# Values of a recurrence and two retentions projected as token tiles ahead of three attention stages, instead of as guest panels that are transposed

## The chip, the cores and the metric

One core of one Trainium2 chip runs the whole program. The metric is the device time of one execution in microseconds. The engines are PE (matmuls), DVE (vector), ACT (scalar), POOL (GpSimd) and SP, which issues the weight loads.

## The reference

Two transformer blocks run one after the other on 512 tokens of width 1024, in float32. The first block (depth 1) has three branches: A is chunked attention with relative positions, B a gated linear recurrence (values `b_i`, gate `b_g`), C latent attention; a gated merge and a feed-forward net follow. The second block has two layers. Each has forgetting attention F and a retention R side by side, then an output projection, a convolutional feed-forward net and a gated embedding. All projections read the same normed input. What matters here:

```
proj = h @ w_in            # a_q a_k a_v b_q b_f b_i b_g ...      first block
y_a  = attention(a_q, a_k, a_v);  y_b = recurrence(b_q, b_f, b_i, b_g)
proj = u @ w_in            # fq fk fv f_logit rq rk rv rg         second block, twice
fox  = forgetting_attention(fq, fk, fv, f_logit)
ret  = silu(rg) * head_group_norm(retention(rotary(rq), rotary(rk), rv))
```

The recurrence is computed chunk by chunk as `scores @ values`, the retention as `(decay * q k^T) @ values`. Both products need the values with tokens on the partitions.

## The kernel before

Weights stream in panels of 128x1024 (512 KB), numbered in one sequence over the whole program (N_A, N_B, N_MA, ... and for each layer N_BLOCK1 + O_F, O_R, O_O). SP loads a panel into one of two slots of `raw`; ACT casts it to float32r (`high`, L845); POOL subtracts for the remainder `w_lo` (`low`, L2051); PE multiplies high and low parts in three matmuls per tile (`products`, L306 to L308), with 24 matmuls a panel; DVE evacuates. Each engine works its own queue in program order. Casts run LOOK = 2 panels ahead of the matmuls.

A panel gives features on partitions (weights stationary, 512 tokens streaming). The values of A and F are the exception: `value_tiles` takes four panels as one group, holds the activations stationary and streams the weights, so that tokens lie on partitions. It runs 96 matmuls over the four banks of `acc`, and DVE scales each bank by a column of 1/rms (`value_tiles` on DVE).

A and F attention go by pairs of heads (`softmax_pair`, on PE, ACT and DVE). A pair has steps qt = 0 to 3 (query tile) and two closing ones: PE computes scores, DVE the row maxima, ACT the exponentials, DVE the normalisation, PE transposes the probabilities, ACT copies them, PE multiplies with the values two steps later. In the gaps PE runs guest pieces: one piece is one of the 8 contraction tiles of a panel, three matmuls. The order is written out by hand: `SHARES8` gives the pieces of each step, 6, 7, 7, 6, 6, in all 32 pieces or four panels a pair. In A the guests are the recurrence's f, q, values and gate; in F the retention's q, k, values and gate (`guest_panels`, evacuated by `guest` or `projected` on DVE). Between these DVE and ACT also compute the recurrence's gates (`gates_b`) and the rotation of the retention's q and k (`turned`, after four small DMAs that swap halves).

The last A pair also carries the scans of the first recurrence pair on DVE (`scan_b`, `key_256_b`, `chunks_b`). The recurrence (`pair_b`) then starts each pair by transposing the four value tiles on PE (`transpose_values`, L343) into the bank `pt`; DVE copies them to `vcur` (`copy_values`). In the retention `values_r` transposes into bank 0 of `acc`, and DVE's `decayed` reads them from there: it subtracts the mean over the 64 values of each head (L1931, L1933), since the head norm removes it anyway, and then multiplies eight score tiles with the decay (L1941). Scores of key tiles (0, 1) and (2, 3) alternate with the outputs of the pair before. Before the retention PE waits until all guest panels are evacuated.

## Time and profile before

| | |
|---|---|
| median of 3 runs | 2325.79 us (2325.03 to 2326.75) |
| span of the profiled execution | 2323.9 us |
| PE matmul row busy | 2298.8 us, 99% |
| DVE, ACT, POOL busy | 47%, 37%, 51% |
| weight loads, queue q1 | 196.87 MB |

The profiled execution is one execution; its span is taken from the first to the last instruction and lies 1.9 us below the median of the runs. The page gives no other time for it. Times in the rows are us from the start of the span.

### The profile page before, as it was taken

How to read it: one execution, taken by the hardware profiler on the slowest of the kernel's cores; microseconds unless marked ns; L12 is line 12 of the kernel's file. 1: busy time of each engine (PE TensorE's matmuls, PEld its weight loads, DVE VectorE, ACT ScalarE, POOL GpSimd, SP SyncE). 2: the span in 40 equal slices, each digit the busy share in tenths (PEclk: the TensorE clock that was granted, in tenths of full speed). 3: DMA queues.
4: the chain of work that ended last, by engine and by line, in shares of the span. 5: the costliest groups of instructions: out<-in, count | busy, mean ns of one | idle time of the engine just before them, and what ended most of it. 6: DMA issues, size and time to landing. Idle time of an engine off the chain costs nothing.

```text
span 2323.9 us, 34938 instructions
## 1 busy us (share of the span) xinstructions
PE 2298.8 (99%) x11446; PEld 1833.9 (79%) x11446; DVE 1090.5 (47%) x1866; ACT 857.0 (37%) x1313; POOL 1180.2 (51%) x1554
## 2 busy tenths in 40 slices
PE   8999999999999999999999999999999999999998
PEld 6777777778888888877788888888777788888886
DVE  5468865444312314536755243354346755242444
ACT  4354454454322224323343222245333343222254
POOL 5346653345555455544345555456534256556563
PEclk9999999999999999999999999999999999999999
DMA  4221121124223222333323323223333222323232
GB/s 168 86 91 51 56 64 64 55 86 130 91 100 109 81 99 91 104 135 100 100 67 106 103 88 108 82 86 109 104 127 91 83 91 99 109 90 104 84 93 82
DMA packets 66859, 218.90 MB, mean 94 GB/s; under 512 B 8241, under 2 KB 8625, under 8 KB 66753
## 3 DMA queue, kind: packets, MB, share of 16 engines
q1 hardware_dynamic: 57888, 196.87, 25.4%
q10 hardware_dynamic: 8864, 20.62, 2.8%
q8 instruction: 66, 1.08, 0.2%
q14 instruction: 41, 0.33, 0.0%
HBM read 211.14 MB, written 2.13 MB: 92 GB/s over the span
## 4 chain that ended last, share of the span: by engine, by line
issue 43%; POOL 39%; PE 14%; DVE 2%; POOLq 1%; ACT 1%; DMA 1%; DVEq 0%; ACTq 0%; SPq 0%
POOL w_lo L2051 38%; PE acc L306 4%; PE acc L308 4%; PE acc L307 4%; POOLq L2098 1%; PE sc L508 1%; PE po L459 0%; PE po L643 0%; PE sc L643 0%; POOLq L2047 0%; DMA raw<-in_w_ple_gate 0%; DMA x<-in_x 0%; POOLq L2059 0%; DVE x_queries L1624 0%; PE po L551 0%
## 5 line engine op out<-in xcount | busy, mean ns | idle before, releaser
L2051 POOL TENSOR_TENSOR w_lo<-raw,w_hi 128x256 fp32r<-128x256 f32 x1486 | 1132.1, 794 | 1076.2 <-ACT w_hi L845 1072.7
L306 PE MATMUL acc<-act_hi,w_hi 128*128 128x512 f32 x1696 | 673.9, 397 | 9.0 <-DVE act_lo L1385 8.0
L308 PE MATMUL acc<-act_hi,w_lo 128*128 128x512 f32 x1696 | 662.5, 391 | 0.0
L307 PE MATMUL acc<-act_lo,w_hi 128*128 128x512 f32 x1696 | 661.9, 390 | 0.0
L845 ACT CAST w_hi<-raw 128x1024 fp32r<-128x1024 f32 (+1 forms) x388 | 390.7, 1017 | 401.5 <-PE acc L308 230.4
L306 PE MATMUL acc<-y_hi,w_hi 128*128 128x512 f32 x1068 | 422.0, 395 | 0.0
L308 PE MATMUL acc<-y_hi,w_lo 128*128 128x512 f32 x1068 | 416.3, 390 | 0.0
L307 PE MATMUL acc<-y_lo,w_hi 128*128 128x512 f32 x1068 | 416.0, 390 | 0.0
L306 PEld LDWEIGHTS acc<-act_hi,w_hi 128*128 128x128 f32 x1696 | 319.4, 188 | 79.2 <-issue 9.6
L308 PEld LDWEIGHTS acc<-act_hi,w_lo 128*128 128x128 f32 x1696 | 319.2, 188 | 67.5
L307 PEld LDWEIGHTS acc<-act_lo,w_hi 128*128 128x128 f32 x1696 | 319.7, 188 | 65.6 <-issue 1.9
L306 PEld LDWEIGHTS acc<-y_hi,w_hi 128*128 128x128 f32 x1068 | 200.7, 188 | 43.5 <-issue 2.2
L308 PEld LDWEIGHTS acc<-y_hi,w_lo 128*128 128x128 f32 x1068 | 200.5, 188 | 42.1
L307 PEld LDWEIGHTS acc<-y_lo,w_hi 128*128 128x128 f32 x1068 | 200.7, 188 | 41.3 <-issue 1.0
L1361 DVE TENSOR_TENSOR x<-x,acc 128x512 f32 x104 | 71.4, 686 | 299.7 <-PE acc L308 299.3
L872 ACT CAST y_hi<-probs 128x512 f32 (+1 forms) x76 | 47.2, 621 | 218.6 <-DVE probs L1804 138.0
L1260 ACT ACTIVATE probs_t<-probs_t 128x512 f32<-128x512 f32 x44 | 27.8, 632 | 245.0 <-DVE probs_t L1983 245.0
L926 ACT ACTIVATE probs<-sc,cols 128x128 f32<-128x128 f32 (+3 forms) x128 | 66.9, 528 | 90.0 <-DVE cols L1450 73.4
L1374 DVE TENSOR_TENSOR y_lo<-probs,y_hi 128x512 f32 x76 | 52.9, 697 | 68.1 <-ACT y_hi L872 68.1
L1975 DVE TENSOR_TENSOR padded<-acc,rstd 128x512 f32<-128x512 f32 x44 | 30.5, 692 | 115.1 <-PE acc L308 113.7
L1385 DVE SCALAR_TENSOR_TENSOR act_lo<-x,params,act_hi (+1 forms) x56 | 48.2, 868 | 60.8 <-ACT act_hi L890 60.8
L890 ACT ACTIVATE act_hi<-x,params (+1 forms) x56 | 40.0, 722 | 92.9 <-DVEq L1363 91.0
(336 smaller groups left out, 2174.5 us busy)
## 6 DMA issues: line engine op xcount, KB each, us to landing
raw<-in_w_ffn_wide SPq DMA_DIRECT2D x120, 512.0 KB, 3.2
raw<-in_w_in SPq DMA_DIRECT2D x102, 512.0 KB, 3.2
raw<-in_w_rest SPq DMA_DIRECT2D x72, 512.0 KB, 3.2
raw<-in_w_gate SPq DMA_DIRECT2D x24, 512.0 KB, 3.2
raw<-in_w_ple_gate SPq DMA_DIRECT2D x16, 512.0 KB, 3.2
raw<-in_w_branch SPq DMA_DIRECT2D x24, 256.0 KB, 2.6
raw<-in_w_ffn_narrow SPq DMA_DIRECT2D x16, 384.0 KB, 3.0
swap<-wab ACTq DMA_DIRECT2D x64, 64.0 KB, 2.0
```

The costliest lines, as they stand in the source:

```text
L306: nc.tensor.matmul(dst, w[0], src[0], start=start, stop=False)
L307: nc.tensor.matmul(dst, w[0], src[1], start=False, stop=False)
L308: return nc.tensor.matmul(dst, w[1], src[0], start=False, stop=stop)
L845: nc.scalar.copy(w_hi[:, number % 4, 0:width], raw[:, number % 2, 0:width]).then_inc(hi_done, 1)
L872: nc.scalar.copy(dst, src).then_inc(S(name + "_hi"), 1)
L890: nc.scalar.activation(dst[0][:, dst[2] + k, :], x[:, k, :], ACT.Copy, scale=par(gains, i0 + k)).then_inc(S("norm_hi"), 1)
L926: nc.scalar.activation(probs[:, u % 2, 0:kw], sc[:, u % 2, 0:kw], ACT.Exp, bias=neg_max[u % 2], scale=scale, accum_out=prob_sum[u % 2]).th ...
L1361: v.tensor_tensor(x[:, i, :], x[:, i, :], acc[:, slot, :], ALU.add).then_inc(acc_free, 1)
L1374: v.tensor_tensor(lo, src, hi, ALU.subtract).then_inc(S(name + "_split"), 1)
L1385: v.scalar_tensor_tensor(lo, x[:, k, :], par(gains, i0 + k), hi, ALU.mult, ALU.subtract).then_inc(S("norm_split"), 1)
L1975: v.tensor_tensor(padded[:, 2:T + 2], acc[:, slot, :], rstd[:, :], ALU.mult).then_inc(acc_free, 1)
L2051: last = nc.gpsimd.tensor_tensor(w_lo[:, slot, cut], raw[:, slot % 2, cut], w_hi[:, slot, cut], ALU.subtract)
```

## The change

The four value panels of the recurrence and of each retention leave the pairs. They become a second value group right behind the first one: `value_tiles` is called twice, once into `wv` and once into `values_early` or `values_late`, ahead of the pairs. A pair keeps three guest panels, 24 pieces, `SHARES_V` = 6, 5, 5, 4, 4. The transposes, `copy_values` and their semaphores go; `linear_outputs` of the recurrence and `decayed` of the retention read the token tiles directly, `decayed` in two halves, one for each head. The guests now rotate over the banks (n % 4), so the A pairs are written out four times on ACT and DVE instead of looping three times. ACT casts four panels ahead of the pairs and three in each. The panels are laid out on the host in the new order.

```diff
-N_A, N_B, N_MA, N_C, N_UP, N_MB, N_MC, N_O, N_FF = 0, 12, 28, 44, 48, 52, 68, 84, 92
+N_A, N_BV, N_B, N_MA, N_C, N_UP, N_MB, N_MC, N_O, N_FF = 0, 12, 16, 28, 44, 48, 52, 68, 84, 92
...
-O_FL, O_F, O_R, O_O = 0, 1, 13, 29
+O_FL, O_F, O_RV, O_R, O_O = 0, 1, 13, 17, 29
...
-    decay_tile = [wb[:, 2:4, :]] + [alias(f"decay{p}", "act_lo", [P, 2, T], skip=(p - 1) * 2 * T * 4) for p in range(1, PAIRS)]
+    decay_tile = [wb[:, 2:4, :]] + [alias(f"decay{p}", "act_lo", [P, 2, T], skip=2 * p * T * 4) for p in range(1, PAIRS)]
...
-    values_early = alias("values_early", "y_hi", [P, PAIRS, T], skip=4 * T * 4)
-    values_hi = alias("values_hi", "act_hi", [P, 3, T], skip=5 * T * 4)
-    values_lo = alias("values_lo", "act_lo", [P, T], skip=6 * T * 4)
+    values_early = alias("values_early", "y_hi", [P, TT, T], skip=4 * T * 4)
+    values_late = alias("values_late", "act_hi", [P, TT, T], skip=5 * T * 4)
+    values_r = [values_early, values_late]
...
-            def transpose_values(name, pair, bank, src):
-
-                for t in range(TT):
-                    last = nc.tensor.transpose(bank[:, t * P:(t + 1) * P], src[:, t * P:(t + 1) * P], c["ident"])
-                last.then_inc(S(name + "_vt"), 1)
...
-            SHARES8 = ((6,), (3, 4), (3, 4), (3, 3), (3, 3))
+            SHARES_V = ((6,), (3, 2), (3, 2), (2, 2), (2, 2))
...
                     for jt in range(it + 1):
                         for hh in range(2):
                             rows = slice(HD * hh, HD * hh + HD)
-                            last = nc.tensor.matmul(po[rows, it * P:(it + 1) * P], vcur[:, jt, rows],
+                            at = pair * P + HD * hh
+                            last = nc.tensor.matmul(po[rows, it * P:(it + 1) * P], values[:, jt, at:at + HD],
                                                     piece(hh, jt, it), start=jt == 0, stop=jt == it)
                 last.then_inc(S(name + "_pv"), 1)
...
             value_tiles(0, N_A + 8, act_in, 0)
+            value_tiles(0, N_BV, act_in, 0)
             pe.wait_ge(acc_free, N_A + 8 + 4)
             for p in range(PAIRS):
-                softmax_pair(p, scores_a(p), guest_panels(p * 4 + N_B, N_B), SHARES8, acc_free, N_A + 12 + 4)
+                softmax_pair(p, scores_a(p), guest_panels(p * 3 + N_B, p * 3 + N_B), SHARES_V, acc_free, N_A + 12 + 4)
...
-                transpose_values("b", p, pt, values_early[:, p, :])
...
-                        pe.wait_ge(S("b_v"), p + 1)
...
-                linear_outputs("b", p, hgrn_piece)
+                linear_outputs("b", p, values_early, hgrn_piece)
...
                 value_tiles(layer, N_BLOCK1 + O_F + 8, attn_in, attn_base)
+                value_tiles(layer, N_BLOCK1 + O_RV, attn_in, attn_base)
                 pe.wait_ge(acc_free, layer + (N_BLOCK1 + O_F + 8 + 4))
                 pe.wait_ge(S("const_loaded"), 48)
                 for p in range(PAIRS):
                     pair = l * 4 + p
-                    softmax_pair(pair + 8, scores_f(p), guest_panels(layer + p * 4 + (N_BLOCK1 + O_R), O_R, attn_in, attn_base),
-                                 SHARES8, acc_free, layer + (N_BLOCK1 + O_F + 12 + 4))
+                    softmax_pair(pair + 8, scores_f(p), guest_panels(layer + p * 3 + (N_BLOCK1 + O_R), p * 3 + O_R, attn_in, attn_base),
+                                 SHARES_V, acc_free, layer + (N_BLOCK1 + O_F + 12 + 4))
...
-                def values_r(p):
-                    pair = l * 4 + p
-                    pe.wait_ge(S("r_rotused"), pair * 2 + 2)
-                    if p:
-                        pe.wait_ge(S("r_v"), pair)
-                    transpose_values("r", pair, value_bank, value_tile_r(l, p))
...
-                values_r(0)
                 scores_r(0, (0, 1))
                 fox(0, (0, 1))
                 scores_r(0, (2, 3))
                 for p in range(1, PAIRS):
-                    values_r(p)
                     scores_r(p, (0, 1))
                     outputs_r(p - 1)
                     scores_r(p, (2, 3))
...
+            split_ahead(0, 0, N_BV, 4)
...
                 def weights(qt):
-                    if qt < 4:
-                        high(p * 2, p * 4, N_B + LOOK + qt)
+                    if qt < 3:
+                        high(0, 0, p * 3 + N_B + LOOK + qt)
 
                 softmax_pair(p, weights, gates_b, -1.0)
 
-            each_of_four(act, pair_a)
+            for p in range(PAIRS):
+                pair_a(p, p == PAIRS - 1)
...
                 load_sums(0)
+                for j in range(4):
+                    high(half, full, N_BLOCK1 + O_RV + LOOK + j)
...
                     def weights(qt):
-                        if qt < 4:
-                            high(half + p * 2, full + p * 4, N_BLOCK1 + O_R + LOOK + qt)
+                        if qt < 3:
+                            high(half, full, p * 3 + (N_BLOCK1 + O_R + LOOK) + qt)
...
-            def copy_values(name, pair, bank):
-
-                dve.wait_ge(S(name + "_vt"), pair + 1)
-                v.tensor_copy(vcur[:, :, :], bank.rearrange("p (t f) -> p t f", f=P)).then_inc(S(name + "_v"), 1)
...
-            def value_tiles(layer, first, i):
+            def factor_columns(i):
 
                 dve.wait_ge(S("col_t"), i + 1)
                 v.tensor_copy(rstd_cols[:, :, :], pt[:, :].rearrange("p (t f) -> p t f", f=P)[:, :, 0:1])
                 dve.drain()
+
+            def value_tiles(layer, first, group, dst):
+
                 for t in range(TT):
                     if t < TT - 1:
-                        dve.wait_ge(S("v_tile"), i * 3 + t + 1)
+                        dve.wait_ge(S("v_tile"), group * 3 + t + 1)
                     else:
                         dve.wait_ge(gemm_done, panel_done(layer + (first + 3)))
-                    v.tensor_scalar(wv[:, t, :], acc[:, (first + t) % 4, :], rstd_cols[:, t, :], None,
+                    v.tensor_scalar(dst[:, t, :], acc[:, (first + t) % 4, :], rstd_cols[:, t, :], None,
                                     ALU.mult).then_inc(acc_free, 1)
...
-            value_tiles(0, N_A + 8, 0)
+            factor_columns(0)
+            value_tiles(0, N_A + 8, 0, wv)
+            value_tiles(0, N_BV, 1, values_early)
...
-                    n = p * 4 + N_B
+                    n = p * 3 + N_B
                     z, key, tmp, less = wb[:, p, :], wa[:, p + 4, :], decay_tmp[:, :], kcur[:, 0, :]
                     if qt == 1:
-                        guest(n, N_B % 4, z)
+                        guest(n, n % 4, z)
...
-                        guest(n + 1, (N_B + 1) % 4, wa[:, p, :])
-                        guest(n + 2, (N_B + 2) % 4, values_early[:, p, :])
+                        guest(n + 1, (n + 1) % 4, wa[:, p, :])
                     if qt == 4:
                         dve.wait_ge(S("b_mixedlog"), p + 1)
                         v.tensor_tensor(z, z, tmp, ALU.add)
                         if last:
                             chunks_b(0)
-                        guest(n + 3, (N_B + 3) % 4, wb[:, p + 4, :], "b_g")
+                        guest(n + 2, (n + 2) % 4, wb[:, p + 4, :], "b_g")
...
-            each_of_four(dve, pair_a)
+            for p in range(PAIRS):
+                pair_a(p, p == PAIRS - 1)
...
-                copy_values("b", p, pt[:, :])
...
-                value_tiles(layer, N_BLOCK1 + O_F + 8, l + 1)
+                factor_columns(l + 1)
+                value_tiles(layer, N_BLOCK1 + O_F + 8, 2 * l + 2, wv)
+                value_tiles(layer, N_BLOCK1 + O_RV, 2 * l + 3, values_r[l])
...
-                    n = layer + p * 4 + (N_BLOCK1 + O_R)
-                    dst = (wab[:, r_query + p, :], wab[:, r_key + p, :], value_tile_r(l, p), wb[:, p + 4, :])
+                    n = layer + p * 3 + (N_BLOCK1 + O_R)
+                    dst = (wab[:, r_query + p, :], wab[:, r_key + p, :], wb[:, p + 4, :])
 
                     def gate():
-                        guest(n + 3, (O_R + 3) % 4, dst[3], "r_g")
+                        guest(n + 2, (n + 2) % 4, dst[2], "r_g")
...
                         def projected(j):
                             dve.wait_ge(gemm_done, panel_done(n + j))
-                            v.tensor_tensor(dst[j], acc[:, (O_R + j) % 4, :], rstd[:, :], ALU.mult).then_inc(acc_free, 1)
+                            v.tensor_tensor(dst[j], acc[:, (n + j) % 4, :], rstd[:, :], ALU.mult).then_inc(acc_free, 1)
...
                         if qt == 3:
                             turned(0)
-                            guest(n + 2, (O_R + 2) % 4, dst[2])
                         if qt == 4:
                             turned(1)
...
                 def decayed(p):
                     pair = l * 4 + p
-                    dve.wait_ge(S("r_vt"), pair + 1)
-                    heads = value_bank.rearrange("p (h f) -> p h f", f=HD)
-                    v.tensor_reduce(head_sums[:, :, 0], heads, AX.X, ALU.add, negate=True)
-                    dve.drain()
-                    v.scalar_tensor_tensor(v_ret[p % 2].rearrange("p t (h f) -> p (t h) f", f=HD),
-                                           head_sums[:, :, :].broadcast_to([P, 2 * TT, HD]), 1.0 / HD, heads,
-                                           ALU.mult, ALU.add).then_inc(S("r_v"), 1)
+                    dve.wait_ge(S("r_s"), pair * 8 + 1)
+                    for hh in range(2):
+                        at = p * P + hh * HD
+                        head, sums = values_r[l][:, :, at:at + HD], head_sums[:, hh * TT:(hh + 1) * TT, :]
+                        v.tensor_reduce(sums[:, :, 0], head, AX.X, ALU.add, negate=True)
+                        dve.drain()
+                        v.scalar_tensor_tensor(v_ret[p % 2][:, :, hh * HD:hh * HD + HD], sums.broadcast_to([P, TT, HD]),
+                                               1.0 / HD, head, ALU.mult, ALU.add)
                     dve.wait_ge(S(f"decay_loaded{p}"), l * 16 + 16)
                     for u in range(8):
                         jt, hh = divmod(u, 2)
...
-    arrays["w_in1"] = cat([fp(aq), fp(ak), token_panels(av), in_turns(fp(bf), fp(bq), fp(bi), fp(bg))])
+    arrays["w_in1"] = cat([fp(aq), fp(ak), token_panels(av), token_panels(bi), in_turns(fp(bf), fp(bq), fp(bg))])
...
+        layers["in2"].append(cat([fp(padded_columns(fl, 0) + padded_columns(fl, FL_LOW)), fp(fq), fp(fk), token_panels(fv), token_panels(rv),
+                                  in_turns(fp(rq), fp(rk), fp(rg)), fp(f(a["w_out_2"])[l])]))
```

## Rows read from the trace of the kernel before

**Rows 1.** page, part 1: busy time of each engine, share of the span, instructions
```profile
PE 2298.8 (99%) x11446; PEld 1833.9 (79%) x11446; DVE 1090.5 (47%) x1866; ACT 857.0 (37%) x1313; POOL 1180.2 (51%) x1554
```

**Rows 2.** waits of PE: us in total, times, longest
```profile
PE acc L306 <- DVE act_lo L1385: 8.0, 2, 7.4
```

**Rows 3.** timeline of PE, first value group: start us, us, line, operation
```profile
56.83 0.39 PE L306 MATMUL acc<-w_hi,act_hi 128*128 128x512 f32 x1
...
78.37 0.39 PE L308 MATMUL acc<-w_hi,act_lo 128*128 128x512 f32 x1
```

**Rows 4.** timeline of POOL, end of layer 0's F pairs; brackets: idle before
```profile
1131.57 3.92 POOL L2051 TENSOR_TENSOR w_lo<-raw,w_hi 128x256 fp32r<-128x256 f32 x4 [5.64 <-ACT w_hi L845]
1140.02 5.58 POOL L2051 TENSOR_TENSOR w_lo<-raw,w_hi 128x256 fp32r<-128x256 f32 x8 [4.52 <-ACT w_hi L845]
```

**Rows 5.** timeline of PE, start of the second recurrence pair
```profile
231.59 0.66 PE L343 MATMUL pt<-consts,values_early 128*128 128x128 f32 x4
232.18 1.16 PE L643 MATMUL sc<-wa,kcur 64*128 64x128 f32 x16
```

**Rows 6.** timeline of PE, retention scores of layer 0
```profile
1148.82 0.70 PE L746 MATMUL sc<-wab 64*128 64x256 f32 x4
...
1150.36 1.13 PE L746 MATMUL sc<-wab 64*128 64x512 f32 x4
```

**Rows 7.** timeline of DVE, products of the retention's second pair
```profile
1149.55 0.76 DVE L1941 TENSOR_TENSOR s_ret<-sc,decay 128x256 f32<-128x256 f32 x2 [1.05 <-PE sc L746]
```

**Rows 8.** timeline of PE, first scores of the third and fourth A pair
```profile
140.11 0.49 PE L508 MATMUL sc<-wa 64*128 64x128 f32 x4
...
170.83 0.49 PE L508 MATMUL sc<-wa 64*128 64x128 f32 x4
```

**Rows 9.** timeline of ACT, third A pair, step 3
```profile
157.85 0.63 ACT L965 ACTIVATE decay_tmp<-decay_tmp 128x512 f32<-128x512 f32 x1 [2.50 <-DVE decay_tmp L1568]
159.56 0.48 ACT L933 COPY probs_t<-pt 128x384 f32<-128x384 f32 x1 [1.08 <-PE pt L426]
```

**Rows 10.** timeline of PE, third A pair, second transposes of step 3
```profile
161.37 0.49 PE L426 MATMUL pt<-consts,probs 128*128 128x128 f32 x3
```

**Rows 11.** timeline of DVE, third A pair, row maximum of step 2
```profile
151.75 0.57 DVE L1450 CUSTOM_DVE_ANT_0 sc<-sc,tab 128x384 f32<-128x384 f32 x1 [1.09 <-PE sc L508]
```

**Rows 12.** windows, the last A pair: busy time of each engine, clock, DMA
```profile
170.80:201.50 30.70, 30.70 (x174) 22.92 (x172) 25.39 (x55) 18.56 (x36) 15.86 (x18) 1.00 0.17 53
```

**Rows 13.** timeline of DVE, last A pair: the scans, the last normalisation
```profile
181.49 3.36 DVE L1593 TENSOR_TENSOR_SCAN cums<-x,wb 128x256 f32<-128x256 f32 x6
...
194.24 0.48 DVE L1465 TENSOR_SCALAR probs<-probs,cols 128x512 f32<-128x512 f32 x1
```

**Rows 14.** timeline of PE, last A pair: the last transposes
```profile
195.39 1.09 PE L445 MATMUL sc<-consts,probs 128*128 128x128 f32 x8
```

**Rows 15.** timeline of PE, last F pair of layer 0: scores of step 3
```profile
1124.76 1.13 PE L508 MATMUL sc<-wab 64*128 64x512 f32 x4
```

**Rows 16.** timeline of DVE, layer 0's last F pair and retention's start
```profile
1130.84 0.49 DVE L1465 TENSOR_SCALAR probs<-probs,cols 128x512 f32<-128x512 f32 x1
...
1131.84 1.22 DVE L1899 TENSOR_TENSOR swap<-swap,tab 128x512 f32<-128x512 f32 x1
...
1134.32 0.69 DVE L1419 TENSOR_TENSOR values_early<-acc,rstd 128x512 f32<-128x512 f32 x1
...
1135.97 0.68 DVE L1899 TENSOR_TENSOR swap<-swap,tab 128x512 f32<-128x512 f32 x1
...
1137.53 0.69 DVE L1419 TENSOR_TENSOR wb<-acc,rstd 128x512 f32<-128x512 f32 x1
...
1140.12 0.69 DVE L1931 TENSOR_REDUCE head_sums<-acc 128x8 f32<-128x512 f32 x1 [0.21 <-issue]
1140.90 0.69 DVE L1933 SCALAR_TENSOR_TENSOR vcur<-head_sums,acc 128x512 f32<-128x512 f32 x1
1141.50 1.28 DVE L1941 TENSOR_TENSOR s_ret<-sc,wb 128x512 f32<-128x512 f32 x2
```

More of the change, by code:

```diff
@@ L137, in build @@
     swap2 = alias("swap2", "act_hi", [P, 2, T])
-    values_early = alias("values_early", "y_hi", [P, PAIRS, T], skip=4 * T * 4)
-    values_hi = alias("values_hi", "act_hi", [P, 3, T], skip=5 * T * 4)
-    values_lo = alias("values_lo", "act_lo", [P, T], skip=6 * T * 4)
+    values_early = alias("values_early", "y_hi", [P, TT, T], skip=4 * T * 4)
+    values_late = alias("values_late", "act_hi", [P, TT, T], skip=5 * T * 4)
+    values_r = [values_early, values_late]
+    assert offset["act_lo"] == offset["act_hi"] + 8 * T * 4
     assert offset["wb"] == offset["wa"] + 8 * T * 4
@@ L162, in build @@
     lev_bank = [sc[:, 0, :], sc[:, 1, :], acc[:, 2, :], acc[:, 3, :]]
-    value_bank = acc[:, 0, :]
     cum_dram = nc.dram_tensor("cum_dram", (HEADS, T), F32).ap()
@@ L167, in square_r @@
         return wb[:, (p + 1) % PAIRS, :]
-    def value_tile_r(l, p):
-        return values_early[:, p, :] if l == 0 else values_hi[:, p, :] if p < 3 else values_lo[:, :]
     def attn_tiles(l):
@@ L538, in scores_f, with linear_outputs @@
                 return lambda qt: head_scores(qt, wab[:, f_query + p, :], wab[:, f_key + p, :])
-            SHARES8 = ((6,), (3, 4), (3, 4), (3, 3), (3, 3))
+            SHARES_V = ((6,), (3, 2), (3, 2), (2, 2), (2, 2))
             SHARES6 = ((6,), (2, 3), (2, 2), (2, 2), (2, 3))
-            def linear_outputs(name, pair, piece):
+            def linear_outputs(name, pair, values, piece):
                 pe.wait_ge(S(name + "_st", 1), pair + 2)
@@ L2223, in lay_out @@
             at += tiles
-        layers["in2"].append(cat([fp(padded_columns(fl, 0) + padded_columns(fl, FL_LOW)), fp(fq), fp(fk), token_panels(fv),
-                                  in_turns(fp(rq), fp(rk), fp(rv), fp(rg)), fp(f(a["w_out_2"])[l])]))
+        layers["in2"].append(cat([fp(padded_columns(fl, 0) + padded_columns(fl, FL_LOW)), fp(fq), fp(fk), token_panels(fv), token_panels(rv),
+                                  in_turns(fp(rq), fp(rk), fp(rg)), fp(f(a["w_out_2"])[l])]))
         layers["ffn_wide"].append(cat(wide))
```

## The prediction

> **What bounds the kernel now.** I read the page first: the matmul row of PE is busy 99% of the span of 2323.9 us, no other engine above 51% [rows 1]. The reader is to see that PE is the only candidate, but also that this row cannot prove it, since matmul ends are modelled. So I read two more views. PE's waits, longest first: the largest sum is 8.0 us, at two panels that the change doesn't touch, and every other entry is smaller [rows 2]. Then PE's timeline, where only the starts count: the 96 matmuls of one value group start between 56.83 and 78.37, that is 0.2267 us apart [rows 3]. A guest piece (three such matmuls) costs 0.68 us. PE therefore issues back to back, and what counts is how many matmuls it issues and where other engines come within reach of holding it.
>
> The Trainium skill ("Perfetto Trace Analysis", section Identifying the Most-Contended Engine) says that matmul busy share is a bad measure and that the share of weight loads is to be taken. Here that is 79% [rows 1], which would make a fifth of PE free and the removal of PE work worth less. The even starts [rows 3] speak against reading it as free time, so it doesn't enter the sum.
>
> **The change, part by part.**
>
> Moved panels. Three new value groups (recurrence, retention of layer 0, of layer 1), each 96 matmuls x 0.2267 = 21.76 us [rows 3]: +65.3. Twelve pairs lose 8 pieces x 0.68 = 5.44 us each: -65.3. The number of matmuls is the same, so this is zero if every pair really gets shorter by 5.44. Loads, casts and w_lo subtractions are as many as before, one per panel, in the same order of numbers on SP's, ACT's and POOL's queues; ACT now casts four panels in a run ahead of the pairs and three in each. The value group of before got its four panels in time with the same look-ahead, so I charge nothing; the bound is one wait of a panel's w_lo, four POOL instructions of about 0.7 us [rows 4], some 3 us a group.
>
> The transposes. A group of four costs PE 0.59 us (231.59 to 232.18) [rows 5], and there are twelve: 7.0 us at most. In the recurrence they stand on PE's packed path and their DVE copy goes too: three later pairs give 3 x 0.59 = -1.8; the first is counted with the last A pair below. In the retention they are hidden: scores (2, 3) of a pair start at 1148.82, scores (0, 1) of the next at 1150.36 [rows 6], and the bank that these write is freed by a DVE product that starts at 1149.55 and runs two instructions in 0.76 [rows 7], so until 1150.3. Without the transposes PE waits there for DVE instead. I take nothing for the three later pairs of a layer; the other end is 0.57 each.
>
> Shorter steps. In each pair PE's step 0 keeps 6 pieces; steps 1 to 4 lose two each, 1.36 us. Whoever answers PE inside a step now has that much less time.
>
> A pairs. A pair takes 30.72 us (140.11 to 170.83) [rows 8] and should take 25.3. On ACT the exponential of the gates (157.85, waiting 2.50 for DVE) is queued ahead of the copy of the transposed probabilities (159.56, which waited 1.08 for PE) [rows 9], and PE's second transposes of that step (161.37) need this copy [rows 10]. PE comes 2 x 1.36 earlier at the step's start and 0.68 more at the transposes, 158.0. DVE can't follow: before its row maxima of step 2 it waited 1.09 for PE's scores [rows 11], so that is the most its chain of gate arithmetic can come forward; I take 0.7, since ACT's own gate functions stand between. The exponential then starts near 157.15 and the copy behind it (0.5 each) ends near 158.2. PE waits about 0.3 us with the semaphore. In the first pair DVE starts less loaded and I take nothing; two pairs: +0.6. Bounds: 0, and 1.36 a pair (a whole step's cut given back).
>
> The last A pair. Here DVE also runs the scans of the first recurrence pair and is busy 25.39 of 30.70 us [rows 12]. Six scans take it from 181.49 to the row maxima of step 2 without a pause, and it comes to the last normalisation at 194.24, ending 194.7 [rows 13]; nothing on that way depends on the guests taken out. PE's last transposes started at 195.39 [rows 14] and can't start before 194.75. So PE gains 0.64 up to here, then 2 pieces (1.36), then the first pair's transposes (0.59): 2.6 in all at the start of the recurrence, where 5.44 + 0.59 would be due. DVE keeps pace behind that: it loses the value guest, its scans no longer run beside POOL, and the copy of the values is gone. Term: -2.6. What is late next is DVE's last guest and the split of the output, and I find them just in time.
>
> F pairs. Steps 1 and 2 leave DVE free (it waits for scores), and steps 3 and 4 lose the value guest, so three pairs a layer give 5.44 in full. The bound on the other side: the rotated copies (four DMA each) land late by up to 0.7 us a pair.
>
> The last F pair and the retention. The scores of step 3 start at 1124.76 [rows 15]; that point comes 2.72 earlier. From there PE waits for the gate panel that DVE evacuates last (1137.53, 0.69) [rows 16]. DVE before: last normalisation 1130.84, a rotation beside POOL's subtractions (1131.84: 1.22 us, where the one of 1135.97 took 0.68), the guest 1134.32, second rotation, gate. POOL's run from 1131.57 [rows 4] belongs to the panel that is no longer cast in this step, so the first rotation costs 2.2 rather than 3.1, and the guest's 0.9 goes. The gate then waits for its own panel: it ends 10.95 us after the step's start instead of 13.46. Behind it come the split of the output and the means of the values. The mean took 1.38 (1140.12 to 1141.50) [rows 16] as one pair of instructions over 512 values from PSUM; now it is two pairs over 256 from SBUF. Taking half of the streaming part off each leaves 0.51 + 0.33 a half, 1.68: +0.3 a pair. The products start 1.65 earlier counted from the step, 4.35 earlier in all, and the chain scores, products, free bank carries this through two retention pairs; PE gets some back from its shorter path and I arrive at 4.7 a layer by the second pair's scores, unchanged after. Due would be 5.44 + 4 x 0.57.
>
> In that number stands 0.6 a layer for a collision. A product with both inputs in SBUF took 1.22 beside POOL and 0.68 alone [rows 16]; the means' second instruction read PSUM and took 0.69 in the middle of POOL's run of 1140.02 [rows 4, 16]. Now it reads the values from SBUF while POOL subtracts. Bounds: 0, and four half instructions each held by a whole POOL instruction of 0.7, 2.8 a layer. The Trainium skill ("SBUF — State Buffer", section SBUF: two separate sides) has it that a DVE instruction with two SBUF inputs and a GpSimd instruction exclude each other for a whole instruction; the rows agree, and by the rule alone the term would be the upper bound.
>
> Nothing for: the loops written out on ACT and DVE in the A pairs (a few instructions fetched more; no row shows such a fetch hold an engine), the factor columns split off, the decay tiles shifted, the evacuation of the new groups (one DVE instruction of about 0.7 us per tile, behind PE's 1.36 a tile), the wait for the first scores in place of the transposes (DVE comes there later than PE).
>
> **Sum.** +65.3 - 9 x 5.44 (49.0) + 0.6 - 2.6 - 1.8 - 2 x 4.7 (9.4) = +3.1 us on the span of 2323.9: 2327.0. The median of the runs lies 1.9 above that span, so 2328.9 against 2325.8. A measurement of this kernel tells about 0.2%, 4.65 us, from no change.
>
> **Rivals.**
> PE's count decides: all twelve transposes come off and every pair pays its 5.44. For it: PE shows no waits today. Against: DVE's packed row in the last A pair and in the last F pair. Time: 2325.8 - 7.0 = 2318.8. It decides if DVE's chain there turns out shorter by 3 us than [rows 13, 16] make it. Chance 0.12.
> The softmax chain holds PE once in every ordinary pair: the engine that answers PE in the shorter steps (ACT's copy behind the exponential in A, DVE's row maxima behind the rotation in F) comes half a step's cut late, 0.7 us in nine pairs, 6.3 in place of my 0.6: 2325.8 + 3.1 + 5.7 = 2334.6; with the whole cut of 1.36, 2340.5. For it: the copy had 1.08 us of slack [rows 9], PE gains 3.4 by then. Against: in F the steps before have DVE waiting for PE. It decides from 0.3 us a pair. Chance 0.25.
> The change doesn't shorten the pairs because the panels come late: the new group eats four panels in a run. Price 3 us a group, 2338. The even starts of [rows 3] speak against it. Chance 0.03.
> My forecast, gains and losses nearly cancel: 0.6, with a range of its own from 2326 to 2332.5.
>
> Range: 2320.5 to 2336.5, which leaves out half of the first rival, the third, and the far end of the second. Faster by over 0.2% (under 2321.1): 0.12. Slower by over 0.2% (over 2330.4): a sixth of my forecast's chance and the second and third rivals, 0.38. Between: 0.5.
>
> **What would show it.** Right: A pairs about 25.3 to 25.6 us long, F pairs shorter by 5.4; the last A pair near 28; in the retention the distance of 1.54 between scores (2, 3) and the next scores unchanged, now with a wait on DVE; no transposes of values. Wrong: PE waits on w_lo in the new groups; pairs longer than 26.5; second transposes waiting on ACT; retention pairs shorter than 5.1 us.

## The result and the profile after

The changed kernel takes 2332.77 us (median of five runs) against 2325.03 us of the kernel before in the same comparison: a ratio of 1.0034, 95% interval 1.0023 to 1.0044, so 7.7 us or 0.34% slower. The forecast was 2328.9 with a range of 2320.5 to 2336.5: the time lies inside, 3.9 us above the forecast and just above the 2326 to 2332.5 that belonged to it alone. Since the kernel before ran 0.8 faster in this comparison than in the earlier one, the difference itself is 4.6 us more than the +3.1 of the forecast. "Within 0.2%" had been given the larger chance, 0.5; what came is "slower", given 0.38. The profiled execution of the changed kernel spans 2332.5 us.

Busy times on its page (part 1) say as little as before [rows 1]: PE is busy 2.0 us less, while the span grew by 8.6; where PE waits has to be read elsewhere.

```profile
PE 2296.8 (98%) x11398; PEld 1827.6 (78%) x11398; DVE 1082.9 (46%) x1878; ACT 857.6 (37%) x1313; POOL 1169.5 (50%) x1554
```

The view that answers to [rows 2] is PE's waits (engine, line and releaser: us in total, times, longest). The first entry and the two on L813 and L353 are old. The two behind DVE's products of the retention (`s_ret`, L1929) were there and have grown. New are the one behind its gate (L1401) and four short ones in the attention pairs, two of them shown:

```profile
PE acc L303 <- DVE act_lo L1372: 7.9, 2, 7.5
PE sc L738 <- DVE s_ret L1929: 4.7, 8, 1.7
PE sc L813 <- ACT probs_t L1289: 1.8, 1, 1.8
PE acc L353 <- DVE y_lo L1372: 1.6, 2, 1.3
PE acc L738 <- DVE s_ret L1929: 1.6, 7, 0.2
PE sc L738 <- DVE wb L1401: 1.5, 2, 1.1
PE pt L428 <- DVE probs L1450: 1.4, 5, 0.4
PE sc L499 <- ACT probs L909: 1.2, 1, 1.2
```

The same view of the kernel before had, for the largest of the grown ones:

```profile
PE sc L746 <- DVE s_ret L1941: 0.8, 2, 0.4
```

The stages are then measured by the starts of marked matmuls, term by term in the order of the prediction's sum (us; the kernel after less the kernel before):

| term | forecast | by the traces |
|---|---|---|
| three value groups | +65.3 | +65.3 (21.76, 21.77, 21.77) |
| nine ordinary pairs | -49.0 + 0.6 | -47.7 (A 15.67, F 15.70 and 16.32) |
| last A pair | -2.6 | -3.1 (31.30 to 28.16) |
| three later B pairs | -1.8 | -1.6 (0.51, 0.50, 0.54) |
| last F pair and retention, twice | -9.4 | -5.1 (57.46 to 55.05; 57.45 to 54.78) |
| sum | +3.1 | +7.8 |

The sum agrees with the medians (+7.7). The spans of the two profiled executions differ by some 0.7 more: 0.9 less at the start, 1.2 more behind the second retention and 0.4 between the stages. Executions differ at the two ends by that much without any edit there (the first A pair starts at 99.10 to 100.71 in the eleven kernels with the group ahead of it; from the second layer's head means to the end it is 476.1 to 477.2 us in the eleven with the same code there).

An A pair is read off the starts of its first scores (start us, duration, line, operation), as in [rows 8]; a short row of idle time stands in the last pair, before the scores of step 3:

```profile
124.95 0.49 PE L499 MATMUL sc<-wa 64*128 64x128 f32 x4
...
176.06 0.49 PE L499 MATMUL sc<-wa 64*128 64x128 f32 x4
...
191.73 1.13 PE L499 MATMUL sc<-wa 64*128 64x512 f32 x4 [1.18 <-ACT probs L909]
```

From 124.95 two pairs take 51.11, 25.55 each where it was 30.72. The loss against 5.44 stands where it was charged, at the second transposes of step 3: they start 0.47 behind the matmul ahead of them, where it was 0.23 in the kernel before (161.14 to 161.37):

```profile
142.58 0.40 PE L305 MATMUL acc<-act_hi,w_lo 128*128 128x512 f32 x1
143.05 0.52 PE L417 MATMUL pt<-consts,probs 128*128 128x128 f32 x3
```

The retention of layer 0 is the place of the miss. In the kernel before, PE's wait behind the first products was 0.40 us, and from the second pair's first scores to the head means (L558) it took 19.97:

```profile
1142.84 0.70 PE L746 MATMUL sc<-wab 64*128 64x256 f32 x4 [0.40 <-DVE s_ret L1941]
...
1144.78 1.13 PE L746 MATMUL sc<-wab 64*128 64x512 f32 x4
...
1164.75 1.99 PE L558 MATMUL sc<-wb,consts 128*128 128x512 f32 x4
```

In the changed kernel, PE's timeline from the gate's evacuation on, output-projection matmuls left out (brackets: idle before, and what ended it):

```profile
1140.22 1.13 PE L738 MATMUL sc<-wab 64*128 64x512 f32 x4 [0.35 <-DVE wb L1401]
1141.16 0.84 PE L738 MATMUL acc<-wab 64*128 64x384 f32 x4
...
1145.25 0.70 PE L738 MATMUL sc<-wab 64*128 64x256 f32 x4 [1.67 <-DVE s_ret L1929]
1146.18 0.49 PE L738 MATMUL acc<-wab 64*128 64x128 f32 x4 [0.23 <-DVE s_ret L1929]
1146.84 2.08 PE L738 MATMUL sc<-wab 64*128 64x512 f32 x4 [0.17 <-DVE s_ret L1929]
1148.70 1.50 PE L738 MATMUL acc<-wab 64*128 64x384 f32 x4
1150.13 2.46 PE L752 MATMUL po<-s_ret,vcur 128*64 128x128 f32 x40
1152.52 0.70 PE L738 MATMUL sc<-wab 64*128 64x256 f32 x4
...
1154.07 1.13 PE L738 MATMUL sc<-wab 64*128 64x512 f32 x4 [0.62 <-DVE s_ret L1929]
...
1159.83 1.13 PE L738 MATMUL sc<-wab 64*128 64x512 f32 x4 [0.17 <-DVE s_ret L1929]
...
1169.26 1.98 PE L550 MATMUL sc<-wb,consts 128*128 128x512 f32 x4
```

DVE in the same stretch (answers to [rows 16]): the gate, the mean of pair 0 in its four instructions, the first product, then the means of pairs 1 and 2, each behind a wait for the pair's first scores:

```profile
1139.23 0.69 DVE L1401 TENSOR_TENSOR wb<-acc,rstd 128x512 f32<-128x512 f32 x1
...
1141.73 0.42 DVE L1920 TENSOR_REDUCE head_sums<-values_early 128x4 f32<-128x256 f32 x1 [0.21 <-issue]
1142.24 0.88 DVE L1922 SCALAR_TENSOR_TENSOR vcur<-head_sums,values_early 128x256 f32<-128x256 f32 x1
1143.04 0.41 DVE L1920 TENSOR_REDUCE head_sums<-values_early 128x4 f32<-128x256 f32 x1
1143.53 0.47 DVE L1922 SCALAR_TENSOR_TENSOR vcur<-head_sums,values_early 128x256 f32<-128x256 f32 x1
1143.92 1.28 DVE L1929 TENSOR_TENSOR s_ret<-sc,wb 128x512 f32<-128x512 f32 x2
...
1148.94 0.42 DVE L1920 TENSOR_REDUCE head_sums<-values_early 128x4 f32<-128x256 f32 x1 [1.75 <-PE sc L738]
...
1155.23 0.42 DVE L1920 TENSOR_REDUCE head_sums<-values_early 128x4 f32<-128x256 f32 x1 [0.82 <-PE sc L738]
```

The scores at 1146.84 take 2.08 us where the same four matmuls take 1.13 at 1140.22. The windows of that stretch (length, busy time of each engine, then the granted clock, DMA share, GB/s) say why: behind PE's wait the clock is granted at 0.50, its lower level of 1.2 GHz, and comes back around 1150.

```profile
1140.00:1145.00 5.00, 3.36 (x14) 1.82 (x14) 4.48 (x8) 4.68 (x6) 3.59 (x5) 1.00 0.80 307
1145.00:1147.00 2.00, 1.35 (x10) 0.76 (x10) 2.00 (x7) 1.98 (x3) 2.00 (x4) 0.97 0.55 172
1147.00:1150.00 3.00, 3.00 (x8) 1.03 (x8) 1.18 (x4) 0.08 (x1) 0.33 (x1) 0.50 0.65 221
1150.00:1152.00 2.00, 2.00 (x36) 1.87 (x36) 1.93 (x5) 0.00 (x0) 0.00 (x0) 0.93 0.07 29
```

In layer 1 the wait is as long (1.60) and the clock stays at 1.00. There something else is late, the second rotation, whose rotated copy comes by DMA, and with it the gate and PE's first scores. From the timelines of DVE and of PE, the last row being the wait of 1.60:

```profile
1824.54 0.69 DVE L1886 TENSOR_TENSOR wab<-wab,tab 128x512 f32<-128x512 f32 x1 [1.00 <-DMA swap<-wab]
```

```profile
1827.72 1.13 PE L738 MATMUL sc<-wab 64*128 64x512 f32 x4 [1.10 <-DVE wb L1401]
...
1832.69 0.70 PE L738 MATMUL sc<-wab 64*128 64x256 f32 x4 [1.60 <-DVE s_ret L1929]
```

The kernel before has no wait for a rotated copy in any F pair; the changed one has it in all eight, 0.23 to 1.96 us.

### The profile page after: what moved, and what is told of

It is laid out like the page before. It is cut to its first block, busy times and chain, and to the rows that moved or that the text cites. A ratio compares the mean times of both kernels' runs of the same rounds, so it can differ in the third digit from the quotient of the medians.

```text
span 2332.5 us, 34686 instructions
## 1 busy us (share of the span) xinstructions
PE 2296.8 (98%) x11398; PEld 1827.6 (78%) x11398; DVE 1082.9 (46%) x1878; ACT 857.6 (37%) x1313; POOL 1169.5 (50%) x1554
## 4 chain that ended last, share of the span: by engine, by line
issue 43%; POOL 38%; PE 13%; DVE 2%; POOLq 1%; ACT 1%; DMA 1%; DVEq 0%; ACTq 0%; SPq 0%
POOL w_lo L2039 38%; PE acc L303 4%; PE acc L305 3%; PE acc L304 3%; POOLq L2086 1%; PE po L450 0%; PE po L634 0%; PE sc L499 0%; PE sc L634 0%; POOLq L2035 0%; DMA raw<-in_w_ple_gate 0%; DMA x<-in_x 0%; POOLq L2047 0%; DVE cums L1579 0%; DVE x_queries L1611 0%
## 5 line engine op out<-in xcount | busy, mean ns | idle before, releaser
L303 PE MATMUL acc<-act_hi,w_hi 128*128 128x512 f32 x1632 | 648.5, 397 | 9.1 <-DVE act_lo L1372 7.9
L305 PE MATMUL acc<-act_hi,w_lo 128*128 128x512 f32 x1632 | 636.9, 390 | 0.0
L304 PE MATMUL acc<-act_lo,w_hi 128*128 128x512 f32 x1632 | 636.3, 390 | 0.0
L303 PE MATMUL acc<-y_hi,w_hi 128*128 128x512 f32 x1036 | 409.4, 395 | 0.1
L305 PE MATMUL acc<-y_hi,w_lo 128*128 128x512 f32 x1036 | 403.7, 390 | 0.0
L304 PE MATMUL acc<-y_lo,w_hi 128*128 128x512 f32 x1036 | 403.4, 389 | 0.0
L303 PEld LDWEIGHTS acc<-act_hi,w_hi 128*128 128x128 f32 x1632 | 307.1, 188 | 77.0 <-issue 9.5
L305 PEld LDWEIGHTS acc<-act_hi,w_lo 128*128 128x128 f32 x1632 | 306.9, 188 | 65.1
L304 PEld LDWEIGHTS acc<-act_lo,w_hi 128*128 128x128 f32 x1632 | 307.3, 188 | 62.7 <-issue 1.9
```

Of the source, the lines that this page charges most:

```text
L303: nc.tensor.matmul(dst, w[0], src[0], start=start, stop=False)
L304: nc.tensor.matmul(dst, w[0], src[1], start=False, stop=False)
L305: return nc.tensor.matmul(dst, w[1], src[0], start=False, stop=stop)
```

## The experiments

All times are medians. "Against before" is the difference to the median of before in the same comparison, where the changed kernel has +7.7. Its five runs lie between 2330.91 and 2335.01, so a difference of 1 or 2 us between two versions isn't settled by their medians; where one is read below, the stage times of the traces, each of one execution, carry it.

| kernel | median us | against before | ratio, 95% interval |
|---|---|---|---|
| changed | 2332.77 | +7.7 | 1.0034, 1.0023 to 1.0044 |
| mean ahead of the wait | 2331.88 | +6.5 | 1.0024, 1.0015 to 1.0034 |
| means in the value group | 2333.48 | +8.1 | 1.0034, 1.0022 to 1.0046 |
| scans spread | 2331.07 | +5.7 | 1.0025, 1.0016 to 1.0034 |
| recurrence alone changed | 2327.67 | +2.3 | 1.0009, 1.0000 to 1.0018 |
| means in the F pairs | 2326.34 | +1.1 | 1.0004, 0.9995 to 1.0013 |
| scans where DVE waits | 2330.64 | +5.4 | 1.0023, 1.0013 to 1.0033 |
| both edits | 2323.23 | -2.0 | 0.9992, 0.9983 to 1.0001 |
| idle transposes back in | 2334.96 | +9.8 | 1.0040, 1.0026 to 1.0054 |
| gaps filled with due work | 2320.95 | -4.3 | 0.9981, 0.9972 to 0.9990 |
| gap filled with idle work | 2331.19 | +5.9 | 1.0028, 1.0017 to 1.0040 |

**Mean ahead of the wait.** In `decayed`:

```
-                    dve.wait_ge(S("r_s"), pair * 8 + 1)
+                    if p == 0:
+                        dve.wait_ge(S("r_s"), pair * 8 + 1)
```

> The changed kernel, with one wait moved: in the retention DVE takes the head means of pairs 1 to 3 before it waits for the pair's first scores; pair 0 keeps the wait ahead of its mean. Theory A, the new wait is what the retention lost: in the changed kernel DVE's first product of pair 0 comes 4.5 us earlier against the last F pair than before (as forecast), but the first product of pair 1 only 2.6 us earlier, because the mean of pair 1 stands 1.75 us waiting for a score that it doesn't need. With the mean ahead of the wait this run gets 1.7 to 2.3 us a layer back: 2328.2 to 2329.4 against 2325.0 of before and 2332.8 of the changed kernel, and the wait of 0.8 us in pairs 2 and 3 is gone from DVE's rows. Rival B, the mean itself is too long (1.68 us in four instructions where it took 1.38 in two, 2.19 in pair 0) and the place of the wait hardly matters: 0 to 0.8 us in all, 2332.0 to 2332.8, and PE's wait of 1.67 us in pair 0 stays as it is under both.

The medians give back 1.2 us, near rival B's 0 to 0.8 and far from theory A's 3.4 to 4.6. The trace says why A was too high. DVE now takes the mean of pair 1 at once, and its products end early; but then it waits 2.06 us for PE, which has the scores (0, 1) and the outputs of the pair before to do first (4.16 us, more with the clock down):

```profile
1146.74 0.42 DVE L1921 TENSOR_REDUCE head_sums<-values_early 128x4 f32<-128x256 f32 x1
...
1152.67 0.76 DVE L1930 TENSOR_TENSOR s_ret<-sc,decay 128x256 f32<-128x256 f32 x2 [2.06 <-PE sc L738]
```

So the mean's lag of 1.75 us stood mostly beside PE's work. What the wait costs is 0.8 us a layer, in the later pairs and before the last outputs: layer 0, which has the fall of the clock in both kernels, goes from 55.05 to 54.25. Layer 1 went from 54.78 to 55.08, since here the clock fell in it too.

**Means in the value group.** The mean moves to `value_tiles`, which centres each tile in place behind its evacuation; the outputs read `values_r[l]`:

```
+                    if centred:
+                        centre(dst[:, t, :])    # reduce over 8 heads, then one product
```

> The changed kernel, with the head means taken off the retention: as each token tile of the retention's values is evacuated in the value group, DVE subtracts its eight head means in place (one reduction and one product over 512 values, about 1.4 us a tile beside 5.44 us of PE), and the retention's outputs read that tile. Theory A and B together (wait and length of the mean are the whole shortfall of the last F pair and the retention): PE's wait of 1.67 us in pair 0 and the lag of 1.75 us in pair 1 both go, 3.5 to 4.5 us a layer: 2323.8 to 2325.8, about the time of before. By A alone it is as the run with the wait moved, 2328 to 2329.5. Rival C, the shortfall is the granted clock (0.50 for some 3 us in layer 0 alone): then layer 0 gains some 1.5 us and layer 1 nothing, 2331.3. A loss would show in the value group if DVE's evacuation falls behind there: PE would wait on an evacuated bank.

No gain in the median, but the trace splits it. The last F pair with the retention falls to 50.81 and 51.53 us, 4.2 and 3.3 less, as expected of A and B together. And each layer's first F pair grows from 25.27 to 29.09 and 29.07: the four tiles of a group end 1.36 us apart at its end (not 5.44, as the expectation first says), DVE centres them one behind the other, and the first softmax of the stage stands behind that. PE's row:

```profile
1044.23 1.03 PE L499 MATMUL sc<-wab 64*128 64x256 f32 x4 [2.19 <-ACT probs L909]
```

The clock at 0.50 has moved along: it shows behind this wait (0.57 over 1044 to 1048) and no longer in the retention.

**Means in the F pairs.** Same centring, one tile a pair where DVE waits for PE:

```
+                        if qt == 0 and p == 0:
+                            centre(0)
                         if qt == 1:
                             projected(0)
+                            if p:
+                                centre(p)
```

> The changed kernel, with the head means taken off the retention as in the run that centred in the value group, but one token tile in each F pair, at places where DVE waits for PE: tile 0 in the first pair's step 0 (DVE waits 2.07 us there), tiles 1 to 3 in step 1 of the later pairs, behind the query's evacuation (1.57 us); a tile costs 1.4 us. In the run with the means in the group the last F pair and the retention fell from 55.05 and 54.78 to 50.81 and 51.53 us, and the first F pair grew from 25.27 to 29.09, since all four tiles end 1.36 us apart at the group's end and the centring of the last stood ahead of the softmax. Theory (wait and mean are the retention's whole shortfall, and their cost is nothing where DVE waits): first F pair 25.3 to 25.6, the later ones at most 0.3 longer, last pair with retention 50.8 to 51.5; 3.2 to 4.2 us a layer less than the changed kernel: 2324.4 to 2326.4. Rival: what DVE does in the pairs comes back in each pair's steps (0.6 us each): 2328 to 2331.

2326.34, 6.6 us less than the changed kernel against before, as the theory had it. The first F pairs are at 25.27 and 25.26 again, the last with the retention at 50.80 and 51.46. PE's wait of 1.67 is gone, and the clock is 1.00 throughout both retentions:

```profile
1143.25 0.70 PE L738 MATMUL sc<-wab 64*128 64x256 f32 x4
...
1144.79 1.13 PE L738 MATMUL sc<-wab 64*128 64x512 f32 x4 [0.48 <-DVE s_ret L1933]
```

**Gap filled with idle work.** To part the wait from the clock, twelve transposes into a bank that nobody reads were put in front of `scores_r(0, (2, 3))` of the changed kernel:

```
                 fox(0, (0, 1))
+                for t in range(12):
+                    nc.tensor.transpose(acc[:, 0, ...], values_r[l][:, t % 4, ...], c["ident"])
```

> The changed kernel, with twelve transposes into a bank that nobody reads (about 1.8 us of PE) where PE waits 1.6 to 1.7 us for DVE's products in pair 0 of each retention. In the profiles so far the granted clock stood at 0.50 for some 4 us right behind this wait in seven of twelve layers that have it, and in none of the eight without it (before, the means in the group, the means in the F pairs, both edits), so that scores of 1.13 us took 1.9 to 2.1. Theory G, the clock falls because PE stands still there: with PE kept busy no stretch of the two retentions shows less than 1.00, last F pair and retention come to 53.4 to 53.8 in layer 0 and stay at 54.8 in layer 1, or better; one or two falls saved, 1.5 us each: 2329.5 to 2331.5 against 2332.8. Rival H, the fall has nothing to do with the wait: it shows again, and the time is 2332.8 to 2333.2.

The count in that text is wrong: it is six of the eight layers with a wait of 1.6 us or more at this place, and none of fourteen with 0.5 or less. (The kernel with the idle transposes, below, has waits of 1.2 and 1.1 there and one fall; its other fall, at 1634, stands behind another wait of 1.9.) With PE kept busy neither retention shows less than 1.00, and the last F pair and retention take 53.57 and 54.37 us: 1.5 us less in layer 0, 0.4 in layer 1 (there the first scores, ahead of the filled gap, already come 0.4 earlier). The same windows as above:

```profile
1144.00:1146.00 2.00, 1.43 (x12) 0.71 (x10) 2.00 (x6) 1.98 (x4) 2.00 (x4) 1.00 0.40 100
1146.00:1149.00 3.00, 2.83 (x28) 1.70 (x28) 2.04 (x7) 0.52 (x1) 0.78 (x2) 1.00 0.64 229
```

Theory G holds, with two reserves: the wait alone doesn't settle it, since two layers had it and no fall, and the filled gap was profiled in one execution, two layers.

**Idle transposes back in.** Four transposes ahead of each pair's first scores, where `values_r` had them, into that unread bank:

```
+                    unused(p)                   # 4 transposes of values_r[l], nobody reads them
                     scores_r(p, (0, 1))
                     outputs_r(p - 1)
```

> The changed kernel with four transposes a pair put back into the retention ahead of each pair's first scores, as idle work: they write a bank that nobody reads, and DVE's means and waits stay as in the changed kernel. Theory of the prediction, the transposes were hidden there behind DVE's products: PE waits 0.4 us (0.17 and 0.23) at that place in the changed kernel and 0.59 of transposes fill it, so 0 to 0.3 a pair, 2332.8 to 2334.8. Rival, a transpose costs its 0.59 wherever it stands: 2337.5.

2.0 us more by the medians, 0.2 above the range of the theory; by the trace 0.65 and 0.51 us a layer, 0.15 a transposed pair in place of 0.59. Most of each was hidden, as the prediction took it.

**Scans spread, and scans where DVE waits.** Both take scans of the recurrence's first pair out of the last A pair. The first puts four of the six in step 1 of the second and third pair; the second puts all six in front of the last guest of the first three pairs. The second's edit:

```
+                        if p == 0:
+                            dve.drain()
+                            scan_b(0, 1, 128)
+                        elif p < 3:
+                            scan_b(0, 2, 256, ((p - 1) * 256,))
```

> The changed kernel, with four of the six scans of the recurrence's first pair moved out of the last A pair: two of 256 columns into the second pair's step 1, two of 128 into the third's, two of 128 stay. Theory D, DVE bounds the last A pair (it gave back 3.1 us where 5.4 were due): the last A pair gets 1.5 to 2.6 us shorter (28.2 to between 25.6 and 26.7) and the ordinary pairs, where DVE has some 5 us free, stay at 25.4 to 25.6: 2330.2 to 2331.3 against 2332.8. Rival E, ACT's exponential chain or PE's own count bounds the last pair: unchanged there. Rival F, DVE has no room in the ordinary pairs either: what the last pair gains comes back as longer second and third pairs, 2332 to 2334.

> The changed kernel, with all six scans of the recurrence's first pair taken out of the last A pair and put where DVE waits 1.67 us for its last guest in step 4 of the pairs before: four of 128 columns (1.3 us) in the first pair, one of 256 (1.05 us) each in the second and third. With four scans in step 1 the last A pair fell from 28.16 to 26.38 and the second and third grew by 0.86 and 0.31, net 0.75 us by the start of the recurrence. Theory D, DVE binds the last pair and a scan costs nothing where DVE waits: last A pair 25.6 to 26.2, the three others within 0.15 of 25.4 to 25.6, the recurrence's start 1.9 to 2.6 us earlier: 2330.2 to 2330.9 against 2332.8. Rival: the gain is given back inside the recurrence's first pair, where ACT and DVE have to be ready: 2332 to 2332.8.

Spread, the last pair falls from 28.16 to 26.38, and the second and third grow to 26.41 and 25.87 (rival F in part). Placed in waits, the last pair falls to 26.09, the others stay at 25.37 and 25.57, and the recurrence starts 2.0 us earlier counted from the first pair; the medians show 2.3. The place is what counts; a scan row and the scores that no longer wait (the 1.18 of 191.73 above):

```profile
122.89 1.37 DVE L1581 TENSOR_TENSOR_SCAN cums<-x,wb 128x128 f32<-128x128 f32 x4
124.49 0.69 DVE L1401 TENSOR_TENSOR wb<-acc,rstd 128x512 f32<-128x512 f32 x1 [0.23 <-PE acc L305]
```

```profile
190.98 1.13 PE L499 MATMUL sc<-wa 64*128 64x512 f32 x4
```

**Recurrence alone changed.** The kernel before, with the edits of the A and B stages only.

> The kernel before with the change made for the recurrence alone: its values are a value group ahead of the A pairs and three guests ride in each A pair; both layers' F pairs and retentions are as before. By the two traces the A and B stages lose 1.4 us: 2326.4 against 2325.0, and the two layers carry the other 6.4 us of the 7.7. Rival: the stages don't add up, since the first group shifts what follows it or a part of the loss lies in the start and the end of the run, where spans differ by about 1 us between two executions anyway: then this run lies at 2327.5 to 2329.

The A and B pairs are those of the changed kernel to 0.04 us, the layers those of before (57.49 and 57.47). The median, +2.3, lies in the range of the rival (2327.5 to 2329) and not at the 2326.4 that was expected; its interval, 0 to 4.2, holds both. So the split by stages rests on the traces, and the 0.9 between them and the median may lie, as the rival has it, at the ends of the run: from the second head means to the end this execution takes 477.1 us, that of before 476.1.

**Both edits, and gaps filled with due work.** The scans and the means together, and then, where PE still waits for DVE between two retention pairs, steps of the output projection that are due later:

```
                 scores_r(0, (2, 3))
+                fox(0, (2,))
                 for p in range(1, PAIRS):
                     ...
                     scores_r(p, (2, 3))
+                    if p < PAIRS - 1:
+                        fox(3, (p - 1,))
-                fox(0, (2, 3))
+                fox(0, (3,))
+                fox(3, (2,))
```

> The changed kernel with both edits: the scans in the waits of the first three A pairs and the means in the F pairs. If each mends a place of its own, the gains add: 2332.8 less 3.2 to 4.2 a layer less 1.9 to 2.6, 2321.8 to 2324.5, against 2325.3 of before. Rival, the gains overlap or come back later: 2325 to 2329.

> The version with both edits (scans in waits, means in the F pairs), with output-projection products of the retention's stage moved into the places where PE still waits for DVE's products between two pairs (0.49, 0.62 and 0.62 us a layer): one product step of the first output panel after pair 0, one each of the fourth panel after pairs 1 and 2 and in front of the last outputs; its bank is the one that the transposes of values held before. A step is 0.68 us of PE that is due later anyway, so each layer gains the waits, 1.7 us, less what the step overhangs, some 0.2 to 0.4: 1.3 to 1.7 a layer, 2319.8 to 2320.6 against 2323.2 of the version without it and 2325.2 of before. Rival: the fourth panel's low part is late on POOL (its run of eight subtractions ended at 1145.6, the first step of that panel stands at about 1148.5), and PE waits for it instead: 2323 to 2325.

The gains add: -2.0 us against before with both, and -4.3 with the gaps filled, 2320.95 us, 0.35 above the range expected and a version faster than both kernels (0.9981, 0.9972 to 0.9990). The bank that the fourth panel uses, bank 0 of `acc`, is the one the change set free. What the scans' edit or filled gaps would give the kernel before was not run, so this doesn't show that the change itself pays. PE has no wait on `s_ret` left:

```profile
1141.79 0.50 PE L303 MATMUL acc<-y_hi,w_hi 128*128 128x512 f32 x1
...
1142.68 1.13 PE L738 MATMUL sc<-wab 64*128 64x512 f32 x4
...
1147.57 0.50 PE L303 MATMUL acc<-y_hi,w_hi 128*128 128x512 f32 x1
...
1148.48 1.13 PE L738 MATMUL sc<-wab 64*128 64x512 f32 x4
```

## Why the prediction was right and wrong

**What held.** PE is the bound and its count carries the sum: value groups to 0.1 us, ordinary pairs to 0.7 in nine. The A pairs lost 0.2 each against 5.44, about as charged and at the place that was named, so the second rival (the softmax chain holds PE in every ordinary pair by 0.7, 2334.6), whose time was nearer to what came, was wrong in its size and, in layer 1's F pairs, which lost nothing, in its mechanism. Layer 0's three F pairs lost 0.6, which the prediction had as a bound and didn't charge: DVE waited 1.96 for the first pair's rotated copy, and PE's transposes in the second pair then waited 0.63 for DVE. The last A pair was bound by DVE, its scans above all; taking them out shows it. The retention's transposes were hidden; putting them back shows it, and the distance of 1.54 between scores (2, 3) and the next ones is 1.55 in the changed kernel (1152.52 to 1154.07), with a wait of 0.62 on DVE.

**What failed.** One term is mis-sized, and it holds 4.3 of the 4.7 us between the two sums; the others' errors are 0.7 and less. It is the 4.7 us a layer for the last F pair and the retention, where 2.4 and 2.7 came. Its first steps are right: the gate ends 10.96 us after the step's start (10.95 forecast), and the first product comes 4.50 us earlier (4.35). Layer 0 still has 4.86 at the second pair's scores. What failed is "unchanged after". From these scores to the head means the kernel before takes 19.97 us in both layers; the changed one takes 22.42 and 20.95. Three things account for the difference:

- The new wait, charged at nothing because "DVE comes there later than PE". In pairs 1 to 3 DVE comes earlier and waits (1.75, 0.82, 0.81; in layer 1 three times 0.81), so that mean and products run one behind the other after the scores: 1.0 us a layer, all of layer 1's excess (20.95 less 19.97). Moving the wait returned 0.8, removing the mean all of it (19.98 in both layers). The mean itself takes 1.67 in these pairs, as charged (1.68).
- The granted clock, which was no step of the prediction at all: 1.5 us in layer 0 (22.42 less 20.95), gone when PE's gap was filled (20.94). The gap is PE's wait of 1.67 us in pair 0, behind a mean of 2.19 us; before, it was 0.40.
- In layer 1 the rotated copy came 1.00 us late, so that only 3.65 of the 4.7 were there at the second pair's scores. The prediction had this as a bound on other pairs, and not in this sum. No run aimed at it, and its cause stays open: it is 1.00 to 1.06 in the six kernels that take the means in the retention, and 0.23 to 0.49 in the four others with the new F pairs.

**The collision.** 0.6 us a layer was charged for the mean's second instructions beside POOL. One of the two in pair 0 took 0.88 (0.82 in layer 1), where it took 0.42 to 0.47 elsewhere: 0.4 a layer. The other ran at 0.47 while POOL was subtracting too; POOL's subtractions at 1142.79 and 1143.68 took 0.93 and 0.91 where the others of that run take 0.72 to 0.74, which fits POOL being held in its turn. The later pairs' means find POOL idle: its run ends at 1147.33. The rule of the Trainium skill that the prediction cites ("SBUF — State Buffer", section SBUF: two separate sides) has one of the two engines held for a whole instruction; with four halves held, the prediction's upper bound was 2.8 a layer. The trace agrees that an instruction can be held, and not with that sum.

## What to carry to other kernels

When an operation's input no longer comes from the engine that used to deliver it, look at where its wait now stands, and put the operation where its engine waits anyway: here the same 1.4 us a tile cost 3.8 us a layer at the end of the value group and nothing measurable in the pairs. A wait charged at nothing has to be followed through every repetition of the loop, not just the first. And count work that leaves an engine as a gap that has to be refilled: the freed bank and PE's waits gave their 2.4 us only once due work was moved into them.

## What was not expected of the hardware

A single wait of PE of 1.6 to 2.2 us was mostly followed by some 3.4 us at a granted clock of 0.50: behind nine of the twelve such waits in all kernels, the last 15 us of a run left out, where the clock falls in every kernel. A fall in the retention cost 1.1 to 1.5 us (22.08 to 22.42 from the second scores to the head means, against 20.94 to 20.96 without one), nearly as much again as the wait. Of the shorter waits one of 1.24 had a fall behind it; where the wait was 0.5 us or less at this place, there was none. The Trainium skill ("TensorE: Matmul & The Clock Gate", section Part 1: The HAM clock gate) has it that activity is what releases the full clock; the trace agrees as far as it goes, since twelve transposes in the gap kept it at 1.00 in both layers.
